# Expert tiles loaded ahead into the room of the residual stream, of modulation rows and of constants

### Which function is being tuned?

```
hx = (x * (1 + sc2) + sh2)                      # tokens, D = 1024
y = hier_moe(tokens, ...)                       # 32 experts, w1, w3: 1024x512, w2: 512x1024, f32
x = layer_norm(ALPHA * x + g2 * y, ln2_g, ln2_b)
...
def run(args):
    xb, e = args
    return (silu(xb @ w1[e]) * (xb @ w3[e])) @ w2[e]
```

### What was edited?

The first layer gets tiles 3 and 7 aside, the second tiles 3, 5, 7, 10 and half of tile 8. Their room is the stream `S` (written to memory row block by row block by ScalarE's queue as soon as it is final), half of `modB`, rows of `hb`, and 2048 columns of the constants, which are reordered so that those used during the experts stay out of them. Behind the first `MEM_V` tile, SyncE's queue reads the stream and the constants back, and VectorE waits for them before the combine. In the second layer the gathered blocks go to four buffers elsewhere instead of two rows of `hb`, and the norm rows are loaded after the fourth expert instead of before the first.

```
-ASIDE = ((), (3, 7, 10))
-BLOCK_BUFFERS = (4, 2)
+ASIDE = ((3, 7), (3, 5, 7, 10))
+HALF_ASIDE = ((), (8,))
...
+    streams = [S[:, a:a + 2, :].rearrange("p a b -> p (a b)") for a in (0, 2)]
+    lent = cst[:, _C["ustrict"]:_C["ustrict"] + half_tile]
+    aside = ((streams, (low_mod, lent)),
+             ((streams[1], low_rows), (streams[0], hb[:, 0:2, :].rearrange("p a b -> p (a b)")),
+              (low_mod, hT[:, half_tile:2 * half_tile]),
               (scr[:, 10400:10400 + half_tile], scr[:, 10400 + half_tile:10400 + 2 * half_tile])))
+    block_rows = ([hb[:, k % 4, :] for k in range(SLOT_BLOCKS[0])],
+                  [scr[:, 4096:5120], modB[:, 1, :], lnB[:, 0, :], lnB[:, 1, :]])
...
             def expert_tile(at):
-                dense(lambda i: d["moe"][l][tile_of(*in_order[at])], 1, in_ring(l, at))
+                src, g = d["moe"][l][tile_of(*in_order[at])], in_ring(l, at)
+                if at in HALF_ASIDE[l]:
+                    sp_.dma_start(slot(g)[:, half_tile:2 * half_tile], src[:, half_tile:2 * half_tile]
+                                  ).then_inc(ring_full[g % RING], 16)
+                else:
+                    dense(lambda i: src, 1, g)
...
             expert_tile(0)
             expert_tile(1)
             if l > 0:
                 sp_.wait_ge(*free_when["routed", l])
                 sp_.wait_ge(rows_out, 16 * 9)
+                load_aside(2)
+                load_aside(3)
+                sp_.wait_ge(tok_out, 16 * 6)
+                sp_.wait_ge(stream_out, 16 * 6)
                 load_aside(1)
-                load_aside(2)
+                sp_.wait_ge(plan_ready, 2)
+                sp_.dma_start(lent, d["moe"][l][tile_of(*in_order[HALF_ASIDE[l][0]])][:, 0:half_tile]
+                              ).then_inc(half_in, 16)
+            else:
+                sp_.wait_ge(stream_out, 16 * 4)
+                load_aside(0)
+                sp_.wait_ge(mod_used, 1)
+                sp_.wait_ge(plan_ready, 1)
+                load_aside(1)
             for at in range(2, 6 * UNROLL - 1):
                 if at not in ASIDE[l]:
                     expert_tile(at)
...
-            dense(lambda i: d["denseB"][l][MEM_V[i]], 2, in_ring(l, 3 * E))
+            dense(lambda i: d["denseB"][l][MEM_V[0]], 1, in_ring(l, 3 * E))
+            for a in range(rows_of(l)):
+                sp_.dma_start(S[:, 2 * a:2 * a + 2, :], stream_d[2 * a * P:2 * (a + 1) * P, :].rearrange(
+                    "(t p) n -> p t n", p=P)).then_inc(stream_back[a], 16)
+            sp_.dma_start(lent, d["consts"][:, _C["ustrict"]:_C["ustrict"] + half_tile]).then_inc(const_in, 16)
+            dense(lambda i: d["denseB"][l][MEM_V[1]], 1, in_ring(l, 3 * E + 1))
...
-            for k in range(min(6, SLOT_BLOCKS[l])):
+            def norm_rows_in():
+                load(lnB[:, 0, :], d["ln2_g"][l:l + 1, :].to_broadcast([P, D]), ln2_in)
+                load(lnB[:, 1, :], d["ln2_b"][l:l + 1, :].to_broadcast([P, D]), ln2_in)
+            for k in range(6 if l == 0 else 2):
                 gather(k)
             pool.wait_ge(kv_out, 16 * (2 * l + 1))
-            load(lnB[:, 0, :], d["ln2_g"][l:l + 1, :].to_broadcast([P, D]), ln2_in)
-            load(lnB[:, 1, :], d["ln2_b"][l:l + 1, :].to_broadcast([P, D]), ln2_in)
+            if l == 0:
+                norm_rows_in()
+            else:
+                gather(2)
+                gather(3)
...
+            def stream_to_memory(t):
+                T["sf"] += 1
+                act.wait_ge(stream_final, T["sf"])
+                act.dma_start(stream_d[t * P:(t + 1) * P, :], S[:, t, :]).then_inc(stream_out, 16)
...
+            dve.wait_ge(stream_back[t // 2], 16 * (l + 1))
             ins = stt(S[:, t, :], S[:, t, :], ALPHA, y0, ALU.mult, ALU.add)
```

More of the change, by code:

```diff
@@ L60 @@
 _o = 0
[L61 to L64, removed]
+for _n, _w in (("ident", 128), ("iota", 128), ("tokid", 4), ("ustrict", 128), ("z0", 128), ("uincl", 128),
+               ("ones", 128), ("z1", 128), ("causal", 128), ("none", 128), ("ge", 128), ("z2", 128),
+               ("gt", 128), ("causal2", 128), ("ropeA", 256), ("ropeB", 256), ("spare", 128)):
     _C[_n] = _o
@@ L128, in program @@
     lnB = sb("lnB", [P, 2, D])
-    small = sb("small", [P, 1024])
+    small = sb("small", [P, 984])
     cact = sb("cact", [P, DC, 2])
@@ L137, in program @@
     idcol = sb("idcol", [P, 2], I32)
-    SCR = 14900
+    SCR = 14884
     scr = sb("scr", [P, SCR])
@@ L227, in program @@
     low_mod, low_rows = (v[:, 2:4, :].rearrange("p a b -> p (a b)") for v in (modB, hb))
-    aside = ((),
-             ((S[:, 2:4, :].rearrange("p a b -> p (a b)"), low_rows), (low_mod, hT[:, half_tile:2 * half_tile]),
+    streams = [S[:, a:a + 2, :].rearrange("p a b -> p (a b)") for a in (0, 2)]
[3 more added lines that the diff above has]
+              (low_mod, hT[:, half_tile:2 * half_tile]),
               (scr[:, 10400:10400 + half_tile], scr[:, 10400 + half_tile:10400 + 2 * half_tile])))
+    block_rows = ([hb[:, k % 4, :] for k in range(SLOT_BLOCKS[0])],
+                  [scr[:, 4096:5120], modB[:, 1, :], lnB[:, 0, :], lnB[:, 1, :]])
     assert 3 * XS_W[1] <= half_tile and 7168 + 5 * XS_W[1] <= 10400
@@ L289, in __call__ @@
             self.at += n
-            assert self.at <= 1024
+            assert self.at <= 984
             return v
@@ L333, in program @@
     tok_d = nc.dram_tensor("tok_scratch", (512, D), F32, kind="Internal").ap()
+    stream_d = nc.dram_tensor("stream_scratch", (512, D), F32, kind="Internal").ap()
     ys_d = nc.dram_tensor("ys_scratch", (2 * 4 * P, D), F32, kind="Internal").ap()
     aside_in = [[sem(f"aside_in{l}_{j}") for j in ASIDE[l]] for l in range(DEPTH)]
+    half_in = sem("half_in")
+    stream_final, stream_out = sem("stream_final"), sem("stream_out")
+    stream_back = [sem("stream_back0"), sem("stream_back1")]
     ring_full = [sem(f"ring_full{i}") for i in range(RING)]
@@ L853, in turn_block @@
                         last = nc.tensor.transpose(ps[:, bank, i * P:(i + 1) * P],
-                                                   hb[:, k % BLOCK_BUFFERS[l], c * P:(c + 1) * P], ident)
+                                                   block_rows[l][k][:, c * P:(c + 1) * P], ident)
                     last.then_inc(rows_T, 1)
@@ L907, in moe_tile @@
                 flat = ring[:, q % RING, :, :].rearrange("p c n -> p (c n)")
+                if type(i) is int and at in HALF_ASIDE[l]:
+                    pe.wait_ge(half_in, 16)
+                    return lambda c: (lent if c * width < half_tile else flat)[:, c * width:(c + 1) * width]
                 return lambda c: flat[:, c * width:(c + 1) * width]
@@ L1477, in gather @@
             def gather(k):
[L1479 to L1482, removed]
+                if k >= 4:
+                    pool.wait_ge(rows_T, 2 * (K0 + k - 4 + 1))
+                pool.indirect_dma_start(block_rows[l][k], None, tok_d,
                                         bass.IndirectOffsetOnAxis(ap=slot_tok[:, k:k + 1], axis=0)
                                         ).then_inc(rows_in[k % 4], 16)
-            for k in range(min(6, SLOT_BLOCKS[l])):
+            def norm_rows_in():
+                load(lnB[:, 0, :], d["ln2_g"][l:l + 1, :].to_broadcast([P, D]), ln2_in)
+                load(lnB[:, 1, :], d["ln2_b"][l:l + 1, :].to_broadcast([P, D]), ln2_in)
+            for k in range(6 if l == 0 else 2):
                 gather(k)
             pool.wait_ge(kv_out, 16 * (2 * l + 1))
-            load(lnB[:, 0, :], d["ln2_g"][l:l + 1, :].to_broadcast([P, D]), ln2_in)
-            load(lnB[:, 1, :], d["ln2_b"][l:l + 1, :].to_broadcast([P, D]), ln2_in)
+            if l == 0:
[3 more added lines that the diff above has]
+                gather(3)
             halves = ys_d.rearrange("r (h n) -> (r h) n", h=2)
@@ L1509, in _ @@
                     load(memV.rearrange("p c t -> p (c t)"), memT_d[l], mem_in)
+                    if l > 0:
+                        norm_rows_in()
             for p in range(2):
@@ L1673, in _ @@
                 root_of_row(t)
+                if t > 0:
+                    stream_to_memory(t - 1)
                 for c in (0, 4):
                     copy_turned(hT8[:, c:c + 4, t * P:(t + 1) * P], 4)
+            stream_to_memory(nt - 1)
             keys_out(0)
@@ L2054, in _ @@
         step(V.memset(mx[:, :], 0.0))
-        step(V.memset(small[:, 1023:1024], 0.0))
         tell(V.memset(mst[:, :, :], 0.0), bias_clear)
@@ L2327, in _ @@
                     tell(V.tensor_copy(mx[:, 1:2], mx[:, 0:1]), mod_used)
-                step(affine(t, lnS[:, 0, :], lnS[:, 1, :]))
+                tell(affine(t, lnS[:, 0, :], lnS[:, 1, :]), stream_final)
                 if t > 0:
@@ L2591, in _ @@
             dve.wait_ge(last_in, loads(l, 1))
+            dve.wait_ge(const_in, 16 * (l + 2))
             for t in range(2):
```

### Where does the old version spend its time?

The page is one execution under the profiler, slowest core; times in us unless marked ns, Lnnn a source line. Parts: engine busy times, 40 slices in busy tenths (PEclk is TensorE's granted clock), DMA queues, the critical chain, the costliest instruction groups (busy, mean ns, idle before and its releaser), DMA issues.

```text
span 2293.1 us, 30415 instructions
## 1 busy us (share of the span) xinstructions
PE 2032.2 (89%) x11971; PEld 1214.0 (53%) x11972; DVE 786.5 (34%) x1836; ACT 456.6 (20%) x1059; POOL 189.3 (8%) x240
## 2 busy tenths in 40 slices
PE   6999999799977779988977777789999999999998
PEld 4566566444433335757533333344875575775574
DVE  1355574111111116646211111115456312466413
ACT  2142112111111112411211111111223112123112
POOL 1000001111111110000111111111000000000000
PEclk9999999999999999999999999999999999999999
DMA  9235649999999985587999999997342332343230
GB/s 378 110 129 236 257 153 375 424 426 426 427 425 426 426 362 209 220 359 257 424 424 425 424 425 426 425 419 272 132 179 112 112 147 110 147 166 135 93 140 19
DMA packets 63304, 640.95 MB, mean 280 GB/s; under 512 B 15916, under 2 KB 16468, under 8 KB 24288
## 3 DMA queue, kind: packets, MB, share of 16 engines
q1 hardware_dynamic: 42160, 588.39, 62.2%
q0 software_dynamic: 19984, 44.74, 5.5%
q10 hardware_dynamic: 1056, 6.37, 0.7%
HBM read 622.50 MB, written 44.17 MB: 291 GB/s over the span
## 4 chain that ended last, share of the span: by engine, by line
PE 63%; DMA 30%; DVE 4%; ACT 2%; issue 1%; SPq 0%; POOL 0%; DVEq 0%
DMA ring<-in_moe 25%; PE ps L887 11%; PE ps L1065 10%; PE ps L538 8%; PE ps L1079 6%; PE ps L1176 5%; PE ps L526 3%; PE ps L715 3%; DMA ring<-in_denseA 3%; PE ps L1248 2%; PE ps L893 2%; PE ps L1044 2%; PE ps L560 2%; PE ps L791 2%; PE ps L603 1%; DMA ring<-in_denseB 1%
## 5 line engine op out<-in xcount | busy, mean ns | idle before, releaser
L887 PE MATMUL ps<-ring,scr 128*64 128x256 f32 (+1 forms) x4736 | 651.2, 426 | 172.6 <-DMA ring<-in_moe 163.9
L887 PEld LDWEIGHTS ps<-ring,scr 128*64 128x64 f32 x4736 | 327.2, 137 | 471.1 <-DMA ring<-in_moe 229.7
L1884 DVE TENSOR_TENSOR scr<-ps,scr 128x512 f32<-128x512 f32 (+3 forms) x98 | 54.7, 558 | 564.9 <-PE ps L887 475.1
L1065 PE MATMUL ps<-ring,hT 128*128 128x512 f32 (+1 forms) x576 | 242.8, 573 | 0.0
L538 PE MATMUL ps<-ring,hT 128*128 128x512 f32 (+1 forms) x512 | 199.0, 547 | 0.5 <-ACT hT L1567 0.5
L1495 POOL DMA_INDIRECT ys_scratch<-scr,ytab x128 | 124.7, 974 | 810.9 <-DVE scr L2546 777.1
L1721 ACT ACTIVATE scr<-ps 128x512 f32<-128x512 f32 x64 | 38.2, 597 | 747.9 <-PE ps L887 680.9
L2546 DVE COPY scr<-ps 128x1024 f32<-128x1024 f32 x64 | 78.3, 1224 | 269.0 <-PE ps L887 243.4
L1065 PEld LDWEIGHTS ps<-ring,hT 128*128 128x128 f32 x576 | 106.6, 190 | 111.5 <-issue 108.6
L1567 ACT ACTIVATE scr<-ps 128x256 f32<-128x256 f32 (+2 forms) x168 | 71.2, 436 | 403.0 <-PE ps L526 402.9
L1079 PE MATMUL ps<-hT,ring 128*128 128x256 f32 x640 | 146.9, 384 | 0.0
(11 more groups left out here) (340 smaller groups left out, 2037.7 us busy)
## 6 DMA issues: line engine op xcount, KB each, us to landing
ring<-in_moe SPq DMA_DIRECT2D x189, 2048.0 KB, 16.0
ring<-in_denseB SPq DMA_DIRECT2D x48, 2048.0 KB, 7.8
ring<-in_denseA SPq DMA_DIRECT2D x36, 2048.0 KB, 16.1
scr<-ys_scratch POOLq DMA_DIRECT2D x6, 1024.0 KB, 7.5
modB<-mod_scratch POOLq DMA_DIRECT2D x10, 512.0 KB, 11.4
ring<-kv_scratch SPq DMA_DIRECT2D x2, 2048.0 KB, 8.6
tok_scratch<-hb POOLq DMA_DIRECT2D x6, 512.0 KB, 3.0
memT_scratch<-modB ACTq DMA_DIRECT2D x2, 1024.0 KB, 6.7
```

The lines of the kernel that those rows point to most:

```text
L887: last = mm(out, lhs(c)[:, 0:64], w(c)[:, half * q:half * (q + 1)], start=(c == 0), stop=(c == n - 1))
L1065: last = mm(T["open"][:, 0:cols], hT16[:, c, t * P:(t + 1) * P], w[:, c, 0:cols], start=(c == 0), stop=(c == DC - 1))
L1884: return V.tensor_tensor(out, a, b, op)
```

### How fast was the old version?

| what | before |
|---|---|
| time, three runs | 2293.01, 2287.87, 2284.24 us; median 2287.87 |
| profiled execution | span 2293.1 us (the longest of the runs took 2293.01) |
| TensorE matmul busy | 2032.2 us (89%) |
| VectorE, ScalarE, GpSimd busy | 786.5, 456.6, 189.3 us |
| expert matmuls (L887) | 651.2 us busy, 172.6 us idle before them, 163.9 of it ended by an expert tile's DMA |
| expert tile, issue to landing | 16.0 us median, 189 tiles |
| HBM | 622.50 MB read, 44.17 MB written |
| chain that ended last | TensorE 63%, DMA 30% (expert tiles 25%) |

### Faster or slower?

The kernel now needs 0.54% more time.

| | before | after |
|---|---|---|
| median | 2289.63 us (13 runs, 2284.24 to 2298.05) | 2302.97 us (13 runs, 2297.09 to 2305.64) |
| ratio | | 1.0054, 95% interval 1.0043 to 1.0065: 12.4 us slower (9.8 to 14.9); the medians differ by 13.3 |
| profiled span | 2293.1 us | 2298.2 us |
| TensorE matmul busy | 2032.2 us | 2038.2 us |
| HBM read, written | 622.50, 44.17 MB | 627.81, 47.32 MB |

A forecast was written before the change was run, and what follows sets the result against it. DMA was taken to bound the expert stages at 420 to 427 GB/s, with TensorE waiting for tiles. Gains of 8 and 4 us less 1 for the read-back made 11 us: 2287.9 to 2277 us, range 2268 to 2287.

The forecast's parts named there:

- The read-back is nearly hidden, 1 us lost: Between the two memory-value tiles ending each layer: 3 MB (7 us) and 2 MB (5 us) read back, costing 1 us.
- The prediction's own sentence on the slow side: Slower case, 2300 us, chance 0.06: first experts wait, and the read-back delays the combine by 5 us in each layer.
- the other half of that sentence: Start of the expert stages: tiles held behind the plan and gathers sharing the DMA engines make the first experts wait.
- The second layer gains 4 us: Layer 1 experts: 3 MB fit into the idle stretch (7.4 us), less slow tile consumption and moved norm rows: 4 us.
- The 2.5 us for the norm rows: Layer 1 experts: 1 MB of norm rows moves into the DMA-saturated stretch, costing 2.5 us.
- The first layer gains 8 us: Layer 0 experts: some 3.9 MB more loaded ahead, 9 us, taken as 8 because ring slots free slowly.
- the tiles held behind the plan: Layer 0: tile 7 and, behind it, tile 2 held until the plan at 341.2 us; might make first experts wait.

### Why was the prediction wrong?

The forecast was 2277 us, a gain of 11 (8 in the first layer's experts, 4 in the second's, 1 lost to the read-back); measured were 12.4 us of loss (ratio 1.0054, 1.0043 to 1.0065). By the profiles the forecast missed by some 21 us: 10.7 at the read-back, 4.8 and 4.7 at the two gains, 0.7 ahead of the first stage. The first made the change a loss; the other two took the gain away.

**The main cause of the loss is the read-back at the end of each expert stage,** the load that brings the displaced stream and constants back. Its 3 MB and 2 MB are in the DMA engines when GpSimd scatters the last expert's rows, and the combine cannot start before those rows have landed and been read again. GpSimd's wait behind the last scatter grew from 4.22 to 9.51 us and from 3.33 to 8.48; in the first layer TensorE idled 5.25 us that it had not idled before (6.63 instead of 2.7 to 2.8 in the second), and the transposes and matmuls behind that pause ran at the lower granted clock (0.50 from 867 to 870 us, where the kernel before had 1.00 from 866 to 869): 8.18 us for the last 16 memory-value matmuls instead of 7.03. In all the ends of the layers took 35.8 and 37.5 us instead of 28.6 and 33.0, 11.7 us more. With the read-back alone, and no more tiles ahead than before, the ends were 35.8 and 37.8 us and the kernel took 2311.5 us; with the same bytes read early in the stage they were 28.4 and 33.7, and it took 2294.3. A kernel with the read-back behind both memory-value tiles still waited 8.03 and 4.82 us behind the last scatter, so the read-back delays it by itself. How much the second memory-value tile adds, which the change queues behind the read-back, was not measured apart.

The Trainium skill says in "DMA: Bandwidth & Descriptors", section "Issuing engines are not separate DMA queues", that transfers issued by the scalar, sync and gpsimd engines run on the same 16 DMA engines and interleave. The trace agrees: the scatter goes out on GpSimd's queue and the read-back on SyncE's, and the scatter still took 5.3 us longer.

Point by point:

- "The read-back is nearly hidden, 1 us lost." This is the step that made the loss. It was weighed against the wrong waits: I compared its landing with the use of the second memory-value tile and with VectorE's combine, and both had room. But the combine's start at 858.1 us was itself the end of a chain of DMA transfers, last scatter, landing, load of the rows, and the read-back went into the engines ahead of that chain. The term was 1 us and measured 11.7. The prediction's own sentence on the slow side, that the read-back delays the combine by 5 us in each layer, is what happened: 5.3 and 5.2 us on the scatter. That its 2300 us lie near the 2303 measured is in part luck: the other half of that sentence did not come true, and the gains that it left standing did not come.
- "The second layer gains 4 us" (7.4 us for 3 MB ahead, less slow slots and 2.5 us for norm rows moved into the stage). It gained nothing: 468.8 us of experts against 467.8 and 468.1 in two profiles of the kernel before. The 3 MB did come in ahead, at 428 GB/s instead of 200. But TensorE had no wait for a tile in the first 64 us before the change, so there was nothing to shorten there; and a tile in other room frees no slot of the ring, so DMA ran out of places to write to (264 GB/s from 1100 to 1115 us, 425 before). Over those 64 us it moved 3.5 MB less than before (362 GB/s instead of 416), against 3 MB that had come in ahead, and the lead was gone when TensorE first waited, 64.1 us into the stage before and 63.6 after. I had seen that slots free slowly and took only part of the gain away for it. That DMA stood still for lack of slots is shown by the issue times; that a deeper ring would have kept the lead was not tried.
- The 2.5 us for the norm rows had a wrong reason. The kernel before loads them at 1092.35 us, 11 us into the stage, and not ahead of it as I had them; the change loads them at 1141.39 us, so their 1 MB of the 3.5 MB leaves a stretch where DMA now has time to spare. How the missing gain divides between lost slots and moved rows is not shown: with the gathers and norm rows of the change, but no tile more ahead, the second layer's experts took 472.6 us, so the tiles may have won some 4 us that these moves cost again.
- "The first layer gains 8 us." It gained 3.2 (486.2 against 489.4). Here TensorE did wait for tiles before the change, from 406.9 us on, so part of the lead counted. DMA fell short here as well, 409 GB/s from 355 to 461 us instead of 420; what else took the rest of the 8 us is not shown.
- That the tiles held behind the plan and the gathers might make the first experts wait did not come true: TensorE had no wait for a tile or a gather in the first layer before 437 us.
- What the prediction did not have: the second layer's gathers of blocks 2 and 3 now wait for the store of the keys, 11 and 6 us later than before. TensorE waited for neither in the profile after, but 1.5 to 5.3 us in three other kernels with gathers into the same room. With the second layer put back to its old form and the first layer's read-back early the kernel took 2290.4 us, ratio 1.0003: the loss was gone, and so was the gain. How much the gathers cost in the usual run of the change was not measured by itself.

The sum by two profiles (2298.2 against 2288.0 us): -3.2 in the first layer's experts, +7.3 at its end, 0 between, +0.7 in the second layer's experts, +4.5 at its end, and 0.7 ahead of the first stage: 10 us, of the 12.4 that the runs show.

### What carries over to other kernels?

Bytes that are added in a gap of the DMA rate can still cost time if a short dependent chain of transfers (here scatter, landing, load) runs through that gap: look for what waits on a landing there, on every queue, not only for who uses the added bytes. Before loading more tiles ahead, look at the waits of the consumer in the stretch where the lead will be used: where it waits for no tile, a lead can pay only if it lasts to the stretch where it does. Here, behind a ring of four, it did not last, because a tile outside the ring frees no slot. Room that is borrowed has to be paid back in bytes: here, in the first layer, 3 MB back for 4 MB ahead in a stage bound by DMA left nothing (ratio 1.0003).

### What did the runs show of the hardware?

A pause of TensorE of 5.25 us (862.05 to 867.30) was followed by a granted clock of 0.50 (the lower of its two levels, 1.2 GHz) from 867 to 870 us and 0.90 to 877, and the end of the layer lost about 2 us beyond the pause: 1.94 and 8.18 us for the transposes and the last matmuls, against 1.06 and 7.03. A shorter pause was followed by either level: at the end of the second layer TensorE paused 2.72 and 2.83 us in the two profiles of the kernel before and had 0.50 in the 3 us behind; with only the first layer changed it paused 2.74 us there and had 1.00, and that end took 31.4 us instead of 32.9 and 33.0. So two ends with the same work can differ by some 1.5 us through the clock. Two profiles of the same kernel differed by 4 us in one stretch (207.6 and 203.4 us between the stages), which is a third of the effect studied here.
